# Two weight splits moved ahead of the last expert pair's outputs, and four value tiles loaded in one go

## The chip, the cores and the metric

One core of a Trainium2 chip runs the whole program: two transformer blocks in fp32, batch 1, 256 tokens, width 1024. The metric is the device time of one execution in microseconds (us). Five engines work side by side, each through its own list of instructions in order: TensorE (PE; PEld is its weight loads), VectorE (DVE), ScalarE (ACT), GpSimd (POOL) and SyncE (SP), which issues nearly all loads from HBM. They wait for each other, and for loads, on semaphores.

## The reference, cut to what matters

A first block of two layers (mixer, cross attention, experts, each followed by a layer norm), and a second block of two layers that starts with differential attention. The change lies at the two borders behind the experts: from layer 0's experts to layer 1's mixer (end A), and from layer 1's experts to the second block (end B).

```python
for layer in range(DEPTH):                       # DEPTH = 2
    mix = even_mixer(x, ...) if layer % 2 == 0 else odd_mixer(x, ...)     # odd: h = x @ w_in, ...
    x = layer_norm(ALPHA * x + mix, ln1_g, ln1_b)
    x = layer_norm(ALPHA * x + memory_cross_attention(x, mem, xq, xkv, xo), ln2_g, ln2_b)
    x = layer_norm(ALPHA * x + grouped_moe(x, router_w, router_bias, e_gate, e_up, e_down), ln3_g, ln3_b)

def grouped_moe(x, ...):                         # 16 experts, two chosen for each token
    for e in range(N_EXPERTS):
        he = jax.nn.silu(xt @ w_gate[e]) * (xt @ w_up[e])
        y = y + combine[:, e:e + 1] * (he @ w_down[e])

# second block, first layer
h = modulate(rmsnorm(x, norm1_g[i]), sh1, sc1)
hc = modulate(rmsnorm(xc, norm1_g[i]), csh1, csc1)
q, k, v = jnp.split(t @ w_in, 3, axis=-1)        # for t = hc and t = h, w_in of width 3 * 1024
```

## The kernel before

**Dense tiles.** All matrix products outside the experts are made nearly exact from three products of rounded halves (`parts`, L710 to L712): high by high, low by high, high by low. A weight matrix comes in tiles of 128x2048 fp32 (1 MB, two DMAs of 512 KB) into `raw`, which has four buffers (`RAW`). ScalarE copies a tile to `w_hi`, rounded (`split`, L1426), GpSimd subtracts that from `raw` in four pieces and writes `w_lo` (`lo`, L644), and TensorE then multiplies. `w_hi` and `w_lo` have three buffers each (`RING`). So tile n's copy needs tile n's load and TensorE's end of tile n - 3, and a load into a buffer of `raw` needs GpSimd's end of the tile that was there. ScalarE's list is written by hand: `ahead()`, called in many places, puts as many splits into it as are allowed, up to three tiles ahead of the product that is under way, and up to `limit`, the first tile behind the experts.

**Experts.** Sixteen experts run in eight pairs, 12 tiles of 1 MB for a pair (`MOE_TILES` = 96), in plain fp32 without a split. Their weights go through 14 buffers that lie in the memory of `w_hi` and `w_lo` (under the name `w_plain`), of `raw`, and of two further arrays, H and V. The last pair's up weights lie in the four buffers of `raw`, its down weights in H and V. The semaphore `used` counts tiles that TensorE is through with. For pair p TensorE makes gate, then pair p - 1's down product (L1176), then up (L1145), then pair p - 1's spread (L1188); the last pair's down and spread come at the end.

`outputs(p)` on ScalarE (L1602) copies a pair's down product out of PSUM, scaled, as the high half; VectorE makes the low half (L2622); `spread(p)` on TensorE (L1188) multiplies both with the slot map, which adds the pair's rows to the tokens'. After the last spread VectorE adds the residual and makes the layer norm (`residual_norm`, L2015 to L2033): full-width steps of 128x1024 at L2028 and L2033, two of each, with a square root on ScalarE (`norm`, L1471) between them.

**Behind the experts.** ScalarE's list goes on with `norm()`, whose first `ahead()` puts three splits there: dense tiles 0, 1 and 2 of the next part. At end B `rms()` follows (L1652, squares and their sums over the rows that the norm has made), and only then `tiles(4)`, whose `ahead()` makes the split of tile 3. TensorE's next product at end A needs the normalised X, transposed; at end B it is `gemm(2, at=1)` on the context, four tiles of values, which doesn't need X, only a free pair of PSUM banks (VectorE's first adds) and the tiles.

**Loads.** SyncE's list: the last pair's down weights, then `cols512`, two dense tiles, each waiting (`slot_wait`) until `used` tells that the expert tile in its buffer of `raw` is done. Then `modulation_columns` (L571), which waits for all 96 tiles of the experts, and behind it the other dense tiles (L457). At end A the order is the same, with a load of the context (L594) behind the wait.

The first lines of `split` are `n = c.get("split")`, `act.wait_ge(raw_landed[s % RAW], use ...)`, `act.wait_ge(tile_used, ...)`, and for the first three tiles behind the experts `act.wait_ge(gs[layer]["used"], MOE_TILES - 8)`.

Of the kernel before, what the change touches and what calls it, by code (L numbers as in the profile page):

```python
# [34 lines left out]
D = 1024  # L35
# [35 lines left out]
def gated_tiles(n_f):  # L71

    return n_f + n_f // 2
# [4 lines left out]
         + 7 + 5 + 2 * (4 + 8 + 4 + 4)  # L78
         + 12 + 4 + gated_tiles(F_FFN // P)
         + 6 + 4 + gated_tiles(F_FFN // P))  # L80


LAYER_TILES = (27, 25)
MOE_AT = (LAYER_TILES[0], LAYER_TILES[0] + LAYER_TILES[1])
# [18 lines left out]
def landed(s):  # L103

    kinds = [kind for kind, _ in SEQUENCE[s % RAW:s + 1:RAW]]
    later = max(0, s - len(SEQUENCE) + RAW) // RAW
    return 32 * (kinds.count("dense") + later) + 16 * kinds.count("ada")


def order_of(n):  # L110

    return n + ADA_BEFORE[min(n, MOE_AT[1])]
# [10 lines left out]
def gate_at(p):  # L123

    return 0 if p == 0 else PAIR_TILES * p - 4


def down_at(p):

    return PAIR_TILES * (p + 1) if p < PAIRS - 1 else MOE_TILES - 4  # L130
# [50 lines left out]
def build(nc, A, out):  # L181
    ctx = ExitStack()
    with ctx:
# [206 lines left out]
        diff_in, diff_out = A["diff_w_in_2"][0], A["diff_w_out_2"][0]  # L390
# [27 lines left out]
        for _, n, rows in mod_parts:  # L418
            loads.append((mod_sums[0][rows, :], bias[0, n]))
# [6 lines left out]
        def _(sp):  # L426
            c = Count()
# [22 lines left out]
            def load(pieces):  # L450

                n = c.get("tile")
                mods_until(ADA_BEFORE[min(n, MOE_AT[1])])
                slot = order_of(n) % RAW
                slot_wait(order_of(n))
                for dst, src in pieces(raw[:, slot, :]):
                    sp.dma_start(dst, src).then_inc(raw_landed[slot], 16)  # L457
                c.add("tile")

            def cols512(w, n0):  # L460

                for h in range(2):
                    def pieces(t, h=h):
                        v = t.rearrange("p (k n) -> p k n", n=512)
                        s = w[h * 512:(h + 1) * 512, n0:n0 + 512].rearrange("(k p) n -> p k n", p=P)
                        return [(v[:, 2 * j:2 * j + 2, :], s[:, 2 * j:2 * j + 2, :]) for j in range(2)]
                    load(pieces)
# [98 lines left out]
            def modulation_columns(layer):  # L566

                sp.wait_ge(gs[layer]["used"], MOE_TILES)
                sp.wait_ge(mod_out, 96 * (layer + 1))
                for cnd in range(2):  # L570
                    sp.dma_start(mod_staged[layer][48 * cnd:48 * cnd + 48, :], mods_rows[layer, cnd]).then_inc(mod_in, 16)  # L571
# [5 lines left out]
            def by256(w, n0, n1):  # L577
                for n in range(n0, n1, 256):
                    cols256(w, n)
# [6 lines left out]
            for layer in range(2):  # L586
                if layer == 0:
                    gemm(A["l0_w_in"], D, 1536)
                    cols256(A["l0_w_in"], 1536)
                    by256(A["l0_xkv"], 0, D)  # L590
                else:
                    cols512(A["l1_w_in"], 0)
                    modulation_columns(0)
                    sp.dma_start(HL, A["ctx_2"][0].rearrange("(t p) d -> p t d", p=P)).then_inc(x_landed, 16)  # L594
                    cols512(A["l1_w_in"], 512)
                    for _, n, rows in mod_parts:
                        sp.dma_start(mod_sums[1][rows, :], bias[1, n]).then_inc(bias_landed, 16)
                    pw = A["l1_pool_w"].rearrange("g (c p) d -> p g c d", p=P)
                    load(lambda t: [(t.rearrange("p (g c d) -> p g c d", g=4, c=2)[:, :, j, :], pw[:, :, j, :])
                                    for j in range(2)])  # L600
                gemm(A[f"l{layer}_w_out"], 0, D)
                if layer == 1:
                    by256(A["l1_xkv"], 0, D)
                gemm(A[f"l{layer}_xkv"], D, 2 * D)
                by256(A[f"l{layer}_xq"], 0, D)
                gemm(A[f"l{layer}_xo"], 0, D)
                moe(layer)

            cols512(diff_in, 2 * D)
            modulation_columns(1)  # L610
            cols512(diff_in, 2 * D + 512)
            by256(diff_in, D, 2 * D)
            by256(diff_in, 0, D)
            gemm(diff_in, 2 * D, 3 * D)
# [51 lines left out]
        def _(pe):  # L666
# [220 lines left out]
            def attention(n, s_groups, scores, n_chunks, pv, fill=None, queries_last=False):  # L887
# [18 lines left out]
                def prob(i, _):  # L906
                    return PB[:, i % 4, :] if s_groups == 1 else PB[:, 2 * (i % 2), :]
# [115 lines left out]
            def cross(layer):  # L1023
# [12 lines left out]
                def scores(i, _, bank):  # L1036
                    h, t = divmod(i, 2)
                    for j in range(2):
                        ins = pe.matmul(bank[:, 0:TOK], QT[:, 2 * h + j, t * P:(t + 1) * P], KT[:, 2 * h + j, 0:TOK],
                                        start=j == 0, stop=j == 1)  # L1040
                    return ins
# [367 lines left out]
        def _(act):  # L1409
            c = Count()  # L1410
            c.n["limit"] = MOE_AT[0]

            def split():

                n = c.get("split")
                i = c.i
                s = order_of(n)
                use = landed(s)
                act.wait_ge(raw_landed[s % RAW], use if i is None else i * (32 * LOOP_TILES // RAW) + use)
                if n >= RING:  # L1420
                    used = n - RING + 1
                    act.wait_ge(tile_used, used if i is None else i * LOOP_TILES + used)
                for layer in range(2):
                    if i is None and 0 <= n - MOE_AT[layer] < RING:
                        act.wait_ge(gs[layer]["used"], MOE_TILES - 8)
                nc.scalar.activation(w_hi[:, n % RING, :], raw[:, s % RAW, :], ACT.Copy).then_inc(hi_done, 1)  # L1426
                c.add("split")

            def ahead(more=RING):

                while c.get("split") < min(c.get("tile") + more, c.get("limit")):
                    split()
# [162 lines left out]
            def experts_gathered(layer):  # L1595


                g = gs[layer]

                def outputs(p):  # L1600
                    act.wait_ge(g["used"], down_at(p) + 4)
                    nc.scalar.activation(o_parts[0].rearrange("p (m n) -> p m n", m=2), PS[:, 6:8, :], ACT.Identity,  # L1602
                                         scale=st[:, p % 2, 0:1]).then_inc(g["o_hi"], 1)

                def gathered(p):
                    act.wait_ge(g["x_full"], p + 1)
                    nc.scalar.activation(xe[p % 2][:, 0:4, :], PS[:, 6, :].rearrange("p (k s) -> p k s", k=4), ACT.Copy)\
                        .then_inc(g["x_ready"], 1)

                def mapped(p):  # L1610
                    act.wait_ge(g["map_full"], p + 1)
                    nc.scalar.activation(st[:, p % 2, 0:1], PS[:, 4, TOK:TOK + 1], ACT.Copy)
                    nc.scalar.activation(slot_map[:, p % 2, :], PS[:, 4, 0:TOK], ACT.Copy).then_inc(g["map_ready"], 1)

                gathered(0)
                mapped(0)
                for p in range(PAIRS):
                    act.wait_ge(g["used"], gate_at(p) + 4)
                    if p:
                        act.wait_ge(g["h_ready"], p)  # L1620
                    nc.scalar.activation(hid_silu, PS[:, 4, :], ACT.Silu).then_inc(g["silu_done"], 1)
                    if p:
                        outputs(p - 1)
                    if p + 1 < PAIRS:
                        gathered(p + 1)
                        mapped(p + 1)
                outputs(PAIRS - 1)

            def experts_all(layer):


                g = gs[layer]
                for p in range(PAIRS):
                    act.wait_ge(g["used"], gate_at(p) + 4)
                    nc.scalar.activation(all_silu.rearrange("p (b n) -> p b n", b=4), PS[:, 4:8, :], ACT.Silu)\
                        .then_inc(g["silu_done"], 1)

            def o_bank():

                b = PS[:, 2 * (c.get("y") % 2), :]  # L1640
                c.add("y")
                return b
# [134 lines left out]
            for layer in range(2):  # L1777
# [93 lines left out]
                with act.If(most <= SLOTS):  # L1871
                    experts_gathered(layer)
                with act.Else():
                    experts_all(layer)
                assert c.get("tile") == c.get("split") == c.get("limit")
                c.n["limit"] = (MOE_AT[1], TOTAL)[layer]
                c.add("y", 2)
                norm()
# [1007 lines left out]
```

## Time and profile before

| | us |
|---|---|
| median of three runs | 2191.41 |
| lowest and highest of them | 2188.7, 2195.02 |
| span of the profiled execution, first to last instruction | 2187.5 |
| TensorE busy in it | 1962.1 (90%) |
| GpSimd busy | 1008.6 (46%) |
| VectorE busy | 746.8 (34%) |
| ScalarE busy | 737.2 (34%) |

The profiled execution has no time of its own but the span: 1.2 us below the lowest of the runs and 3.9 us below their median. Times in the trace are microseconds from the span's start. End A lies around 571 us, end B around 1081 us. Busy shares are averages over stages with different limits; what a wait costs is read from its stage, from the engine that is waited for last.

### The profile page before, as it was taken

The numbers are of one execution on the slowest core, as the hardware profiler recorded it, in microseconds if no ns is written. First come the engines' busy times: TensorE is split into PE (matmuls) and PEld (weight loads), VectorE is DVE, ScalarE is ACT, GpSimd is POOL, SyncE is SP. The second block draws the span as 40 slices with busy tenths as digits, with TensorE's granted clock in tenths as the row PEclk, the third lists the DMA queues.
The fourth block names the chain that finished last, engine by engine and source line by source line (L and its number), as shares of the span: only waits on it lengthen the run. The fifth ranks groups of instructions, "written<-read, shape, count | busy, mean of one in ns | idle before, by whom it ended". The sixth has DMA issues, their size and how long they took to land. (4 is left out here: it accounts for less than half of the span.)

```text
span 2187.5 us, 29236 instructions
## 1 busy us (share of the span) xinstructions
PE 1962.1 (90%) x11525; PEld 1488.9 (68%) x11525; DVE 746.8 (34%) x1336; ACT 737.2 (34%) x1026; POOL 1008.6 (46%) x784
## 2 busy tenths in 40 slices
PE   7879888999789997999887898999999997887998
PEld 5556654555367774554476686789988997767997
DVE  3453232111433133111244777821163214533112
ACT  3332320011233231111134545544364444444342
POOL 6326500000345630000174284088888886516886
PEclk9979998999899998999997998999999999998999
DMA  7535668999857649999953153056565665304662
GB/s 260 191 115 199 235 253 340 409 409 409 301 205 251 237 169 382 409 409 409 367 167 116 58 184 96 1 155 190 181 181 174 181 190 169 116 10 135 183 185 95
DMA packets 294981, 477.02 MB, mean 218 GB/s; under 512 B 16762, under 2 KB 196973, under 8 KB 294733
## 3 DMA queue, kind: packets, MB, share of 16 engines
q1 hardware_dynamic: 288812, 459.82, 59.5%
q10 hardware_dynamic: 6048, 15.53, 2.0%
q8 instruction: 84, 1.38, 0.3%
q14 instruction: 37, 0.30, 0.0%
HBM read 474.15 MB, written 1.15 MB: 217 GB/s over the span
## 5 line engine op out<-in xcount | busy, mean ns | idle before, releaser
L644 POOL TENSOR_TENSOR w_lo<-raw,w_hi 128x512 fp32r<-128x512 f32 x780 | 1008.4, 1327 | 1162.4 <-ACT w_hi L1426 1162.4
L710 PE MATMUL PS<-at_hi,w_hi 128*128 128x256 f32 x1680 | 488.4, 291 | 20.8 <-DVE at_lo L1935 16.9
L1426 ACT ACTIVATE w_hi<-raw 128x2048 fp32r<-128x2048 f32 x195 | 371.7, 1908 | 344.2 <-PE PS L712 335.8
L711 PE MATMUL PS<-at_lo,w_hi 128*128 128x256 f32 x1680 | 481.2, 286 | 0.0
L712 PE MATMUL PS<-at_hi,w_lo 128*128 128x256 f32 x1680 | 481.1, 286 | 0.0
L710 PEld LDWEIGHTS PS<-at_hi,w_hi 128*128 128x128 f32 x1680 | 328.7, 196 | 35.4 <-DVE at_lo L1935 16.3
L711 PEld LDWEIGHTS PS<-at_lo,w_hi 128*128 128x128 f32 x1680 | 328.7, 196 | 3.7 <-issue 2.6
L712 PEld LDWEIGHTS PS<-at_hi,w_lo 128*128 128x128 f32 x1680 | 328.3, 195 | 0.0
L710 PE MATMUL PS<-w_hi,at_hi 128*128 128x512 f32 (+1 forms) x480 | 192.6, 401 | 31.3 <-DVE at_lo L1935 13.7
L711 PE MATMUL PS<-w_lo,at_hi 128*128 128x512 f32 (+1 forms) x480 | 187.8, 391 | 0.0
L712 PE MATMUL PS<-w_hi,at_lo 128*128 128x512 f32 (+1 forms) x480 | 187.6, 391 | 0.0
L2259 DVE TENSOR_TENSOR PB<-PB,PS 128x256 f32<-128x256 f32 x66 | 27.8, 421 | 363.6 <-ACT PB L1513 363.4
L710 PEld LDWEIGHTS PS<-w_hi,at_hi 128*128 128x128 f32 x480 | 94.8, 198 | 67.7 <-issue 18.3
L712 PEld LDWEIGHTS PS<-w_hi,at_lo 128*128 128x128 f32 x480 | 94.4, 197 | 18.5
L711 PEld LDWEIGHTS PS<-w_lo,at_hi 128*128 128x128 f32 x480 | 95.1, 198 | 17.4 <-issue 0.2
L710 PE MATMUL PS<-w_hi,he_hi 128*128 128x512 f32 x264 | 103.2, 391 | 0.0
L711 PE MATMUL PS<-w_lo,he_hi 128*128 128x512 f32 x264 | 103.1, 390 | 0.0
L712 PE MATMUL PS<-w_hi,he_lo 128*128 128x512 f32 x264 | 102.7, 389 | 0.0
L1145 PE MATMUL PS<-w_plain_hi,KT 128*64 128x512 f32 x224 | 99.2, 593 | 2.0 <-issue 1.2
L678 PE MATMUL PS<-raw,spread_c 128*8 128x512 f32 x384 | 77.2, 700 | 26.1 <-DMA raw<-ada_w 24.6
L1145 PE MATMUL PS<-w_plain_lo,KT 128*64 128x512 f32 x224 | 99.5, 594 | 0.0
L2622 DVE SCALAR_TENSOR_TENSOR at_hi<-PS,st,at_hi 128x1024 fp32r<-128x1024 f32 x16 | 20.5, 1284 | 217.7 <-ACT at_hi L1602 217.7
(312 smaller groups left out, 2499.9 us busy)
## 6 DMA issues: line engine op xcount, KB each, us to landing
raw<-ffn_w_gu SPq DMA_DIRECT2D x132, 512.0 KB, 5.0
raw<-ada_w SPq DMA_DIRECT2D x64, 768.0 KB, 5.3
raw<-ffn_w_down SPq DMA_DIRECT2D x66, 512.0 KB, 4.1
raw<-l_e_up SPq DMA_DIRECT2D x48, 512.0 KB, 15.1
raw<-diff_w_in SPq DMA_DIRECT2D x48, 512.0 KB, 4.6
raw<-l_xkv SPq DMA_DIRECT2D x32, 512.0 KB, 5.6
w_plain_hi<-l_e_gate SPq DMA_DIRECT2D x32, 512.0 KB, 15.0
w_plain_lo<-l_e_gate SPq DMA_DIRECT2D x32, 512.0 KB, 15.3
```

The costliest lines, as they stand in the source:

```text
L644: ins = nc.gpsimd.tensor_tensor(w_lo[:, n % RING, part], raw[:, order_of(n) % RAW, part], w_hi[:, n % RING, part].bitcast(F32), ALU.subtract)
L678: ins = pe.matmul(mod_bank[32 * n:32 * n + 8, :], spread_c[:, a % MOD_TILES, :], raw[:, s % RAW, n * 512:(n + 1) * 512], start=a % MOD_TIL ...
L710: pe.matmul(dst, s_hi, m_hi, start=first, stop=False)
L711: pe.matmul(dst, s_hi, m_lo, start=False, stop=False)
L712: return pe.matmul(dst, s_lo, m_hi, start=False, stop=last)
L1145: ins = pe.matmul(PS[r, bank, :], xe[p % 2][:, 4 * h + k, r], tiles[e][:, k * 512:(k + 1) * 512], start=h == 0 and k == 0, stop=h == 1 and ...
L1426: nc.scalar.activation(w_hi[:, n % RING, :], raw[:, s % RAW, :], ACT.Copy).then_inc(hi_done, 1)
L2259: freed(dve.tensor_tensor(h, silu_buf[:, f % 2, :], b[:, TOK:2 * TOK], ALU.mult))
L2622: dve.scalar_tensor_tensor(o_parts[1].rearrange("p (m n) -> p m n", m=2), PS[:, 6:8, :], st[:, p % 2, 0:1], o_parts[0].bitcast(F32).rearra ...
```

## The change

ScalarE's splits of the first two dense tiles behind the experts (`EARLY_SPLITS` = 2) are written ahead of `outputs(PAIRS - 1)`, at both layers, in the branch for gathered experts that runs here as in the other one (`experts_all`). `split` is divided for that: `split_of(n)` makes the split of tile n, and the count is raised by two behind both branches. On SyncE, at end B alone, all four value tiles are loaded ahead of `modulation_columns(1)`; before, two were.

```diff
--- before.py
+++ after.py
@@ -78,6 +78,9 @@
          + 7 + 5 + 2 * (4 + 8 + 4 + 4)
          + 12 + 4 + gated_tiles(F_FFN // P)
          + 6 + 4 + gated_tiles(F_FFN // P))
+
+
+EARLY_SPLITS = 2
 
 
 LAYER_TILES = (27, 25)
@@ -606,9 +609,8 @@
                 gemm(A[f"l{layer}_xo"], 0, D)
                 moe(layer)
 
-            cols512(diff_in, 2 * D)
+            gemm(diff_in, 2 * D, 3 * D)
             modulation_columns(1)
-            cols512(diff_in, 2 * D + 512)
             by256(diff_in, D, 2 * D)
             by256(diff_in, 0, D)
             gemm(diff_in, 2 * D, 3 * D)
@@ -1412,7 +1414,11 @@
 
             def split():
 
-                n = c.get("split")
+                split_of(c.get("split"))
+                c.add("split")
+
+            def split_of(n):
+
                 i = c.i
                 s = order_of(n)
                 use = landed(s)
@@ -1424,7 +1430,6 @@
                     if i is None and 0 <= n - MOE_AT[layer] < RING:
                         act.wait_ge(gs[layer]["used"], MOE_TILES - 8)
                 nc.scalar.activation(w_hi[:, n % RING, :], raw[:, s % RAW, :], ACT.Copy).then_inc(hi_done, 1)
-                c.add("split")
 
             def ahead(more=RING):
 
@@ -1624,6 +1629,8 @@
                     if p + 1 < PAIRS:
                         gathered(p + 1)
                         mapped(p + 1)
+                for n in range(EARLY_SPLITS):
+                    split_of(MOE_AT[layer] + n)
                 outputs(PAIRS - 1)
 
             def experts_all(layer):
@@ -1634,6 +1641,8 @@
                     act.wait_ge(g["used"], gate_at(p) + 4)
                     nc.scalar.activation(all_silu.rearrange("p (b n) -> p b n", b=4), PS[:, 4:8, :], ACT.Silu)\
                         .then_inc(g["silu_done"], 1)
+                for n in range(EARLY_SPLITS):
+                    split_of(MOE_AT[layer] + n)
 
             def o_bank():
 
@@ -1873,6 +1882,7 @@
                 with act.Else():
                     experts_all(layer)
                 assert c.get("tile") == c.get("split") == c.get("limit")
+                c.add("split", EARLY_SPLITS)
                 c.n["limit"] = (MOE_AT[1], TOTAL)[layer]
                 c.add("y", 2)
                 norm()
```

ScalarE at end B, from the last pair's silu (L1621, L1626 in the changed kernel) on; the rows between the branches (L1635, L1642) belong to `experts_all`, which doesn't run here. `l1_used` is the count of expert tiles, `raw_landed0` that of loads into a buffer of `raw`. Before:

```order
L1621 ACTIVATE PB<-PS 128x512 [waits l1_h_ready,l1_used]
L1602 ACTIVATE at_hi<-PS,st 128x1024 [waits l1_used] x2
L1871 UNCONDITIONAL_BRANCH
L1635 ACT_TABLE_LOAD
L1635 ACTIVATE QT<-PS 128x2048 [waits l1_used] x8
L1873 UNCONDITIONAL_BRANCH
L1426 ACTIVATE w_hi<-raw 128x2048 [waits l1_used,tile_used,raw_landed0]
L1426 ACTIVATE w_hi<-raw 128x2048 [waits l1_used,tile_used,raw_landed1]
L1426 ACTIVATE w_hi<-raw 128x2048 [waits l1_used,tile_used,raw_landed2]
```

The two outputs copies (x2, of pairs 6 and 7) stood next to each other, and all three splits behind both. Now:

```order
L1626 ACTIVATE PB<-PS 128x512 [waits l1_h_ready,l1_used]
L1607 ACTIVATE at_hi<-PS,st 128x1024 [waits l1_used]
L1432 ACTIVATE w_hi<-raw 128x2048 [waits l1_used,tile_used,raw_landed0]
L1432 ACTIVATE w_hi<-raw 128x2048 [waits l1_used,tile_used,raw_landed1]
L1607 ACTIVATE at_hi<-PS,st 128x1024 [waits l1_used]
L1880 UNCONDITIONAL_BRANCH
L1642 ACT_TABLE_LOAD
L1642 ACTIVATE QT<-PS 128x2048 [waits l1_used] x8
...
L1882 UNCONDITIONAL_BRANCH
L1432 ACTIVATE w_hi<-raw 128x2048 [waits l1_used,tile_used,raw_landed2]
```

Two splits, each with its wait for its tile's load, stand between the outputs copies of pairs 6 and 7 (the other branch, whose own two splits stand at the dots, is not taken); the third split stands where it was. At end A the list is changed in the same way.

SyncE at end B, from the last pair's down weights in V on. Before:

```order
L540 DMA V<-l_e_down 128x1024 x4
L457 DMA raw<-diff_w_in 128x2x512 x4
L571 DMA QT<-mods_d 48x128 x2
L457 DMA raw<-diff_w_in 128x2x512 x4
L457 DMA raw<-diff_w_in 128x4x256 x16
```

Now:

```order
L543 DMA V<-l_e_down 128x1024 x4
L460 DMA raw<-diff_w_in 128x2x512 x8
L574 DMA QT<-mods_d 48x128 x2
L460 DMA raw<-diff_w_in 128x4x256 x16
L460 DMA raw<-diff_w_in 128x2x512 x8
```

The four DMAs of value tiles 2 and 3 stand ahead of the modulation columns, whose wait is for all expert tiles. The last row of eight is there before too, behind the sixteen.

## Rows read from the trace of the kernel before

**Rows 1.** The page: its first line.

```profile
span 2187.5 us, 29236 instructions
```

**Rows 2.** Timeline of ScalarE, end B; columns: start us, us, engine, line, op, out<-in, count, [idle before, releaser].

```profile
1081.48 1.11 ACT L1602 ACTIVATE at_hi<-PS,st 128x1024 fp32r<-128x1024 f32 x1 [18.79 <-PE PS L1176]
...
1107.15 3.71 ACT L1426 ACTIVATE w_hi<-raw 128x2048 fp32r<-128x2048 f32 x2 [0.16 <-issue]
```

**Rows 3.** Timeline of ScalarE, end A.

```profile
571.63 1.11 ACT L1602 ACTIVATE at_hi<-PS,st 128x1024 fp32r<-128x1024 f32 x1 [18.65 <-PE PS L1176]
...
581.41 1.91 ACT L1426 ACTIVATE w_hi<-raw 128x2048 fp32r<-128x2048 f32 x1 [5.07 <-DMA raw<-l_w_in]
```

**Rows 4.** Timeline of TensorE, both ends: last down product, spread, first and fourth tile.

```profile
567.93 3.65 PE L1176 MATMUL PS<-V,KT 128*64 128x512 f32 x16 [0.91 <-DMA V<-l_e_down]
574.11 2.11 PE L1188 MATMUL PS<-at_hi,at_lo 128*128 128x512 f32 x8 [2.53 <-DVE at_hi L2622]
...
1083.97 3.51 PE L1188 MATMUL PS<-at_hi,at_lo 128*128 128x512 f32 x8 [2.56 <-DVE at_hi L2622]
1090.13 0.47 PE L710 MATMUL PS<-w_hi,at_hi 128*128 128x512 f32 x1 [2.65 <-POOL w_lo L644]
...
1114.14 0.80 PE L710 MATMUL PS<-w_hi,at_hi 128*128 128x512 f32 x1 [5.82 <-POOL w_lo L644]
```

**Rows 5.** Timeline of GpSimd: three tiles at end A, three at end B, the fourth.

```profile
574.62 18.72 POOL L644 TENSOR_TENSOR w_lo<-raw,w_hi 128x512 fp32r<-128x512 f32 x12 [273.45 <-ACT w_hi L1426]
...
1084.47 17.89 POOL L644 TENSOR_TENSOR w_lo<-raw,w_hi 128x512 fp32r<-128x512 f32 x12 [273.97 <-ACT w_hi L1426]
...
1109.14 6.18 POOL L644 TENSOR_TENSOR w_lo<-raw,w_hi 128x512 fp32r<-128x512 f32 x5 [6.78 <-ACT w_hi L1426]
```

**Rows 6.** Timeline of VectorE: full-width norm steps; another norm, end A, end B.

```profile
312.56 1.28 DVE L2033 SCALAR_TENSOR_TENSOR X<-X,mv,PRM 128x1024 f32<-128x1024 f32 x1
...
585.13 1.44 DVE L2033 SCALAR_TENSOR_TENSOR X<-X,mv,PRM 128x1024 f32<-128x1024 f32 x1
...
587.22 1.55 DVE L2028 SCALAR_TENSOR_TENSOR X<-X,hs,PRM 128x1024 f32<-128x1024 f32 x1
...
589.01 1.98 DVE L2033 SCALAR_TENSOR_TENSOR X<-X,mv,PRM 128x1024 f32<-128x1024 f32 x1
...
1096.67 2.32 DVE L2033 SCALAR_TENSOR_TENSOR X<-X,mv,PRM 128x1024 f32<-128x1024 f32 x1
...
1099.64 1.57 DVE L2028 SCALAR_TENSOR_TENSOR X<-X,hs,PRM 128x1024 f32<-128x1024 f32 x1
...
1101.45 2.00 DVE L2033 SCALAR_TENSOR_TENSOR X<-X,mv,PRM 128x1024 f32<-128x1024 f32 x1
```

**Rows 7.** Windows: length, busy PE, PEld, DVE, ACT, POOL, PEclk, DMA share, GB/s.

```profile
312.50:313.90 1.40, 1.40 (x15) 0.21 (x6) 1.33 (x3) 0.00 (x0) 0.00 (x0) 1.00 1.04 410
```

**Rows 8.** Timeline of SyncE: second DMAs of tiles 0 and 1, end B; tile 1, end A.

```profile
1066.42 0.47 SPq L457 DMA_DIRECT2D raw<-diff_w_in  x1
...
1069.09 0.47 SPq L457 DMA_DIRECT2D raw<-diff_w_in  x1
...
558.42 2.35 SPq L457 DMA_DIRECT2D raw<-l_w_in  x1
```

**Rows 9.** DMA issues, same three in order: out<-in, engine, op, count, KB, us to landing.

```profile
raw<-diff_w_in SPq DMA_DIRECT2D x1, 512.0 KB, 13.8
...
raw<-diff_w_in SPq DMA_DIRECT2D x1, 512.0 KB, 13.7
...
raw<-l_w_in SPq DMA_DIRECT2D x1, 512.0 KB, 14.6
```

**Rows 10.** Windows: one microsecond of end B, as the loads run out.

```profile
1081.00:1082.00 1.00, 0.41 (x2) 0.00 (x0) 0.00 (x0) 0.52 (x1) 0.00 (x0) 1.00 0.14 55
```

**Rows 11.** Windows: the last spread at end A and at end B.

```profile
574.10:576.30 2.20, 2.11 (x8) 1.43 (x8) 0.00 (x0) 2.20 (x2) 1.68 (x2) 1.00 0.91 361
...
1083.95:1087.50 3.55, 3.51 (x8) 2.27 (x8) 0.00 (x0) 2.25 (x2) 3.03 (x3) 0.55 1.00 365
```

## The prediction

> **What bounds the kernel now.** I read first the page's span [rows 1], then both ends of the expert stage on ScalarE, TensorE and VectorE, engine by engine, and last the loads. The change touches two places of about 20 us: end A, behind layer 0's experts, and end B, behind layer 1's. At both the chain is the same. ScalarE copies the last pair's outputs (L1602) when the last expert matmul is done, at 571.63 and 1081.48 [rows 2, 3]. VectorE makes the low half (L2622), TensorE spreads it into the token rows (L1188, from 574.11 and 1083.97) [rows 4], and VectorE normalises the result (L2015 to L2033). At end A the next thing is TensorE's transposes of X. At end B it is longer: ScalarE's sum of squares (L1652) of the rows that the norm has made, only then its split of the fourth dense tile at 1107.15 [rows 2], then GpSimd's low half, and TensorE's first matmul of that tile at 1114.14 after 5.82 us of waiting [rows 4]. So at end B the three tiles ahead of it are not what decides: TensorE waits 2.65 us for the first tile's low half at 1090.13 [rows 4], but whatever it gains there it gives back in front of tile four.
>
> Two more things are to be seen. GpSimd subtracts for the first three dense tiles from 574.62 for 18.72 us, and from 1084.47 for 17.89 us [rows 5], beside the whole norm. And VectorE's 128x1024 steps are longer there (1.44 to 2.32 us) than in a norm with GpSimd idle (1.28 us) [rows 6, 7].
>
> **The change, part by part.**
>
> *1. Splits ahead of the outputs.* Two copies are moved in front of L1602 on an in-order engine. What waits behind them is the outputs copy, and behind it VectorE, TensorE and the norm. The copies can't start before their tiles are in. The second DMA of the first tile at end B was issued at 1066.42 and took 13.8 us: 1080.2. The second DMA of the second tile was issued at 1069.09 and took 13.7: 1082.8. At end A the same DMA was issued at 558.42 and took 14.6: 573.0 [rows 8, 9]. These issue times aren't touched by the change. The first tile's copy (1.91 us [rows 3]) is therefore over (1080.2 + 1.9 = 1082.1) before the second tile is in, and the second tile's copy runs from 1082.8 at end B, from 573.0 at end A. Two copies in a row take 3.71 us [rows 2], so 1.85 each. The outputs then start at 1084.65 instead of 1081.48 (+3.15), and at 574.85 instead of 571.63 (+3.2). This is the main term: the copies are put where ScalarE looks idle, but what it would copy isn't there yet.
>
> That the tile is that late is not what the traffic alone suggests: in the microsecond from 1081 the DMA engines are only 0.14 busy, as if all had landed by then [rows 10]. The landing row says 1082.8, and I take that. The Trainium skill's page DMA: Bandwidth & Descriptors (section on why a DMA increments its semaphore by 16 and not by 1) states that a DMA's parts finish independently and that only the full count means that all has landed; a share of 0.14, about two engines of 16, agrees with that. Were the end of the traffic the landing, each delay would be 1.7 us smaller and the sum of both ends about 1.2 us instead of 4.6.
>
> *2. Clock of the spread.* The eight spread matmuls took 2.11 us at end A and 3.51 us at end B [rows 4]; the granted clock was 1.00 in the one stretch and 0.55 in the other [rows 11], so 2.4 GHz and mostly 1.2 GHz, both after about 2.5 us of idle TensorE. With 5.7 us of idleness ahead of it, end A's spread may be as slow as end B's: 0 to +1.4 us. I take +1.4, since the longer idle time is nearer to the slow row. End B is slow already: 0.
>
> *3. GpSimd's subtractions move forward.* With the first copy done at 572.4 and 1082.1, GpSimd starts 2.2 us earlier at each end. Alone, one of its instructions takes about 1.24 us (five in 6.18 [rows 5]), a tile of four 5.0 us. End B: first tile to 1087.1, second 1087.1 to 1092.3, third to about 1098. The norm there starts 3.15 us later. Its first 128x1024 step, whose end comes before 1098, still has GpSimd beside it; the three behind it (1096.67 + 3.15 = 1099.8 and on) don't: 2.32, 1.57 and 2.00 become 1.28 each [rows 6], -2.05 us. End A: third tile's copy stays at 581.41 [rows 3], because its load isn't moved there; GpSimd is done with it near 589. The last three steps were 1.44, 1.55 and 1.98 [rows 6] and, with the delay in, start near 589.7 (585.13 + 3.2 + 1.4): -1.1 us. The first step stays as it is at both ends. Bounds: 0, if GpSimd ends a little later than I work out, and -1.1 and -2.05.
>
> *4. Four value tiles at once.* SyncE issues tiles three and four when the last up matmuls free their buffers instead of behind the wait for all experts at 1081.48. The small loads of the modulation columns (L571) now queue behind 2 MB; TensorE asks for them (L959) only after all value and key tiles of this block, and nothing else is issued between. Tile three is in earlier, but ScalarE's copy of it comes after the outputs anyway and GpSimd reaches it only at 1092, and tile four's copy waits for the sum of squares, not for its load. So 0 on the path. The cover is the norm; without it TensorE could gain at most the 2.65 us in front of tile one. Below zero: the 2 MB stand behind tile two in the same queue, 0; if they were interleaved with it, up to the 2.6 us that lie between the landings of two tiles (1080.2 and 1082.8), at end B alone.
>
> *Sum.* End A: 3.2 + 1.4 - 1.1 = +3.5. End B: 3.15 + 0 - 2.05 = +1.1. Together +4.6 us on a span of 2187.5 [rows 1], so 2192.1. The median of the runs shown (2191.41) is 3.9 us above this span, so the forecast is **2196.0 us**. Nothing behind the two places gives it back: what follows is started by TensorE's progress, layer 1's expert loads too, whose buffers are freed by dense tiles. Without the slow spread it is 2194.6; with the slow spread and the relief halved 2197.6. That is this case's own range.
>
> A difference of 0.3% (6.6 us) is about what a measurement here can tell from no change.
>
> **Rivals.**
>
> *Slower, no relief:* the delay is paid in full, and GpSimd's third tile still runs beside the norm's later steps. It decides in steps of VectorE at L2033: if GpSimd is still at the third tile when the first L2033 starts (near 589.7 and 1099.8), the next steps are as long as before. Against it speaks a margin of about 1.7 us at end B, for it one of only 0.7 us at end A, and that GpSimd's own instructions are longer beside the norm (18.72 us for twelve, against 12 x 1.24 = 14.9 alone [rows 5]). Price: 3.2 + 1.4 + 3.15 = +7.8, so **2199.2**, 0.35% slower.
>
> *Faster, no delay:* the second tile is in about 3.3 us earlier relative to the experts' last matmul than the landing rows say, so the outputs aren't held. Then the relief is all that is left: -1.1 at end A, and at end B 2.05 plus, for the first step, at most what the second gives (2.32 - 1.28 = 1.04): -4.2, so **2187.2**, 0.19% faster. Against it: at end A TensorE waits for the last expert load (0.91 us at 567.93 [rows 4]), which stands ahead in the same queue, so load and matmul shift together.
>
> *The splits gain nothing and cost nothing:* the landing is about at the end of the traffic, delay 1.5 us each, end A's spread at 2.4 GHz, and the relief as above: 3.0 - 3.15, about 0, so 2191.2.
>
> A rule against this change stands in the Trainium skill, page TensorE: Matmul & The Clock Gate, section on what's actually happening: the clock is set by how busy the array has been recently. By it both spreads, behind the longer wait, would be slow, as I took them; by the fast row alone the sum would be 3.2 instead of 4.6. No row of this trace shows a spread after a longer wait.
>
> **How the numbers follow.** Forecast 0.55; slower without relief 0.24; no delay 0.08; neither gain nor cost 0.08; something that no row shows 0.05. The time is the forecast's, 2196.0. The range leaves out the faster rival's end and little of the slower one: with the spread of the runs shown (2188.7 to 2195.0, 3 us to either side) it is 2189.5 to 2201.5. More than 6.6 us slower: most of the slower rival (0.19), the forecast's upper edge with that spread (0.06), and half of the unseen: 0.27. More than 6.6 us faster needs the faster rival and a lucky measurement, or the unseen: 0.05. The rest, 0.68, is within 0.3%.
>
> **What will show it.** In the changed kernel the two copies should stand at about 570.5 and 573.0, and 1080.2 and 1082.8, the second ended by the DMA of its tile, and the outputs copy near 574.9 and 1084.7. If the outputs are where they were, step 1 is wrong and with it the forecast. The spread at end A should take up to 3.5 us. The last three 128x1024 steps of both norms should be near 1.28 us; if not, the slower rival holds. TensorE's fourth tile at end B should start near 1115 plus what end A added, and its wait in front of the first tile should no longer name GpSimd.

## The result, and the profile after

The changed kernel took 2196.07 us (median of 20 runs, 2189.3 to 2201.01), the kernel before 2190.76 (20 runs, 2185.1 to 2196.77). The ratio is 1.0027, 95% interval 1.0017 to 1.0036: 5.9 us slower (3.7 to 7.9; here and below, a ratio in us is the ratio less one, times 2190). The forecast of 2196.0 and its reason hold; two of its terms were mis-sized.

The page of the changed kernel, its first line (before: [rows 1]):

```profile
span 2191.1 us, 29236 instructions
```

One execution differs from the next by several us in places that the change doesn't touch: the last down product starts at 565.25 here and at 567.93 before [rows 4]. So both ends are read from the start of that product on, and the same distances are taken in the other runs below.

Timeline of ScalarE, end A and end B (start, us, engine, line, operation, out<-in, count, [idle before, releaser]); before: [rows 2, 3]:

```profile
567.76 1.91 ACT L1432 ACTIVATE w_hi<-raw 128x2048 fp32r<-128x2048 f32 x1 [17.77 <-DMA raw<-l_w_in]
570.34 1.91 ACT L1432 ACTIVATE w_hi<-raw 128x2048 fp32r<-128x2048 f32 x1 [0.67 <-DMA raw<-l_w_in]
572.15 1.10 ACT L1607 ACTIVATE at_hi<-PS,st 128x1024 fp32r<-128x1024 f32 x1
...
1081.83 1.91 ACT L1432 ACTIVATE w_hi<-raw 128x2048 fp32r<-128x2048 f32 x1 [17.39 <-DMA raw<-diff_w_in]
1084.54 1.91 ACT L1432 ACTIVATE w_hi<-raw 128x2048 fp32r<-128x2048 f32 x1 [0.80 <-DMA raw<-diff_w_in]
1086.36 1.10 ACT L1607 ACTIVATE at_hi<-PS,st 128x1024 fp32r<-128x1024 f32 x1
1087.35 1.90 ACT L1432 ACTIVATE w_hi<-raw 128x2048 fp32r<-128x2048 f32 x1
```

Each early copy is released by the DMA of its tile, the second one last, and the outputs copy stands right behind it. Timeline of TensorE, last down product, spread and what follows (before: [rows 4]):

```profile
565.25 3.65 PE L1178 MATMUL PS<-V,KT 128*64 128x512 f32 x16 [1.20 <-DMA V<-l_e_down]
574.62 3.78 PE L1190 MATMUL PS<-at_hi,at_lo 128*128 128x512 f32 x8 [5.71 <-DVE at_hi L2632]
...
597.48 0.49 PE L712 MATMUL PS<-w_hi,at_hi 128*128 128x512 f32 x1
...
1079.37 3.60 PE L1178 MATMUL PS<-V,KT 128*64 128x512 f32 x16
1088.82 3.78 PE L1190 MATMUL PS<-at_hi,at_lo 128*128 128x512 f32 x8 [5.85 <-DVE at_hi L2632]
1094.32 0.80 PE L712 MATMUL PS<-w_hi,at_hi 128*128 128x512 f32 x1 [1.72 <-DVE X L2025]
1116.35 0.80 PE L712 MATMUL PS<-w_hi,at_hi 128*128 128x512 f32 x1 [3.63 <-POOL w_lo L646]
```

The outputs start 6.90 us (572.15 - 565.25) and 6.99 us behind the last down product, against 3.70 and 3.67 before [rows 2 to 4]: held by 3.2 and 3.3 us. The spread comes after 5.7 and 5.85 us of idle TensorE and is slow at both ends. At end B the wait in front of the first dense tile no longer names GpSimd, and the fourth tile still waits 3.63 us.

Timeline of VectorE, the full-width norm steps at end A and end B (before, without the first step of each norm: [rows 6]), and of GpSimd, three tiles at each end (before: [rows 5]):

```profile
582.18 2.22 DVE L2038 SCALAR_TENSOR_TENSOR X<-X,hs,PRM 128x1024 f32<-128x1024 f32 x1
587.53 1.28 DVE L2043 SCALAR_TENSOR_TENSOR X<-X,mv,PRM 128x1024 f32<-128x1024 f32 x1
...
589.48 1.28 DVE L2038 SCALAR_TENSOR_TENSOR X<-X,hs,PRM 128x1024 f32<-128x1024 f32 x1
590.99 1.28 DVE L2043 SCALAR_TENSOR_TENSOR X<-X,mv,PRM 128x1024 f32<-128x1024 f32 x1
...
1097.11 1.36 DVE L2038 SCALAR_TENSOR_TENSOR X<-X,hs,PRM 128x1024 f32<-128x1024 f32 x1
1100.88 1.28 DVE L2043 SCALAR_TENSOR_TENSOR X<-X,mv,PRM 128x1024 f32<-128x1024 f32 x1
...
1102.82 1.28 DVE L2038 SCALAR_TENSOR_TENSOR X<-X,hs,PRM 128x1024 f32<-128x1024 f32 x1
1104.34 1.28 DVE L2043 SCALAR_TENSOR_TENSOR X<-X,mv,PRM 128x1024 f32<-128x1024 f32 x1
```

```profile
569.75 15.78 POOL L646 TENSOR_TENSOR w_lo<-raw,w_hi 128x512 fp32r<-128x512 f32 x12 [270.66 <-ACT w_hi L1432]
...
1083.81 15.81 POOL L646 TENSOR_TENSOR w_lo<-raw,w_hi 128x512 fp32r<-128x512 f32 x12 [272.61 <-ACT w_hi L1432]
```

GpSimd is done at 585.5 and 1099.6, and every one of these steps that starts behind that takes 1.28 us.

**Both ends in all runs.** "Untouched" are the ends at which the lists of ScalarE and TensorE are those of before up to the spread, in whichever kernel (the base with small tiles, below, among them). The distances run from the start of the last down product, at end A to TensorE's first dense product, at end B to its fourth dense tile. Kernels with the fourth tile's split moved are left out at end B.

| end | kernels | spread, us | distance, us | mean |
|---|---|---|---|---|
| A, untouched | seven | 2.11 to 3.61, mean 2.87 | 28.29 to 29.32 | 28.85 |
| A, two early splits | changed; A alone (two runs) | 3.78, 3.78, 3.72 | 32.23, 31.76, 32.75 | 32.25 |
| A, one early split | one | 3.78 | 29.97 | |
| A, hold alone | one | 3.56 | 33.44 | |
| B, untouched | five (spread: seven) | 2.10 to 3.60, mean 2.69 | 35.96 to 36.34 | 36.12 |
| B, two early splits | changed; B alone | 3.78, 3.78 | 36.98, 38.22 | 37.60 |
| B, one early split | one | 3.78 | 35.53 | |
| B, hold alone | one | 3.78 | 39.81 | |

By these means, of three traces and of two, two early splits cost 3.4 us at end A and 1.5 us at end B (0.9 and 2.1 in the two), 4.9 in all, inside the interval of the runs.

### The profile page after: what moved, and what is told of

Same layout as the page of the kernel before. It is cut to its first block and busy times, and to the rows that moved or that the text cites. A ratio compares the mean times of both kernels' runs of the same rounds, so it can differ in the third digit from the quotient of the medians.

```text
span 2191.1 us, 29236 instructions
## 1 busy us (share of the span) xinstructions
PE 1961.7 (90%) x11525; PEld 1488.7 (68%) x11525; DVE 745.2 (34%) x1336; ACT 737.5 (34%) x1026; POOL 1003.8 (46%) x784
```

## Experiments: the parts alone

All diffs in this part and the next two are against the changed kernel unless another is named.

**Loads alone** (against the kernel before).

```diff
-            cols512(diff_in, 2 * D)
+            gemm(diff_in, 2 * D, 3 * D)
             modulation_columns(1)
-            cols512(diff_in, 2 * D + 512)
```

> The kernel before with SyncE's change alone: four value tiles loaded ahead of the modulation columns at end B, ScalarE's list as it was. My theory (step 4 of the prediction): nothing on the path, 0 us, within 1 us either way; the third tile's copy no longer names a load. Rival: the 2 MB in front of the modulation columns or beside the last loads cost 1.5 us or more, and are then a part of what the changed kernel lost.

Ratio 1.0004 (0.9992 to 1.0016), +0.9 us (-1.8 to +3.5). ScalarE's three splits at end B run in one row, 5.50 us, without a load named; TensorE starts the first tile half a microsecond earlier (11.80 us behind the last down product, 12.32 before) and the fourth at 36.34 (36.33 before). By the trace there is no cost and no gain at end B; the runs alone don't exclude the rival's 1.5 us.

**Early splits at one end.** `EARLY_SPLITS` becomes a pair, one count for each layer: (2, 0) and (0, 2); a third kernel has (2, 0) and SyncE's order of before.

```diff
-EARLY_SPLITS = 2
+EARLY_SPLITS = (2, 0)
...
-                for n in range(EARLY_SPLITS):
+                for n in range(EARLY_SPLITS[layer]):
...
```

> The changed kernel with the early splits behind layer 0's experts only (end A). My theory: end A carries most of the loss: +3.5 us against the kernel before by the prediction, up to +4.0 by the changed kernel's trace, where the end of that norm came 3.96 us later. Rival: the loss is made at end B, and this kernel stays within 1.5 us of the kernel before.

> The early splits behind layer 0's experts only, SyncE's order as before, so that end A stands alone. The earlier run of end A with the new loads gave +8.3 us on five runs, its trace only +2.8 us at TensorE's first dense product. My theory: end A costs +3.1 to +4 us, the larger part of the changed kernel's loss. Rival: end A alone costs the whole of the loss or more, +6 us or above, by something behind the place that I looked at.

> The changed kernel with the early splits behind layer 1's experts only (end B). My theory: the outputs copy 3.2 us later, all four full-width norm steps at 1.28 us, so +0.6 us (by the changed kernel's trace) to +1.1 us (by the prediction). Rival: the delay is not given back, +3 us.

End A with the new loads: 1.0038 (1.0023 to 1.0053), +8.3 us, on five runs only. With the old loads: 1.0021 (1.0007 to 1.0035), +4.6 us. End B: 1.0009 (0.9995 to 1.0024), +2.0 us. End A carries the larger part by the distances, as worked out; the intervals of the runs overlap. That the first of these lies above the whole change is not explained by its trace: end A is 31.76 there, like the others, and its untouched end B 35.96. The second, whose interval (+1.5 to +7.7) holds the expected +3.1 to +4 and part of the rival's range too, doesn't repeat it.

The end B kernel shows what remains of chance in this place. Its full-width norm steps, from VectorE's timeline:

```profile
1100.31 2.67 DVE L2038 SCALAR_TENSOR_TENSOR X<-X,hs,PRM 128x1024 f32<-128x1024 f32 x1
1105.40 1.29 DVE L2043 SCALAR_TENSOR_TENSOR X<-X,mv,PRM 128x1024 f32<-128x1024 f32 x1
```

The first step took 2.67 us beside GpSimd where the changed kernel's took 1.36, and the fourth tile came 1.2 us later than there. The steps behind it are at 1.28 or 1.29 us in both. My expectation of 1.28 us for all four steps was wrong for the first.

**One early split.**

```diff
-EARLY_SPLITS = 2
+EARLY_SPLITS = 1
```

> The changed kernel with one early split at each end instead of two. The first tile lands at about 570.4 and 1080.2 in the clock of the trace of before, so its copy is over at 572.3 and 1082.1 and the outputs wait only 0.7 and 0.6 us. My theory: GpSimd's work is 2 us earlier all the same, so the last norm steps keep their 1.28 us: -0.4 us at end A (+1.0 if the spread there is slow), -1.5 to -2.4 us at end B; together -2.8 to -0.5 us against the kernel before. Rival (the early copies as such cost, not the second tile's late landing): half of the changed kernel's loss, +2 to +3 us.

1.0011 (1.0002 to 1.002), +2.4 us (0.4 to 4.4): the rival's number, and a miss. The hold is as expected (outputs 4.35 and 4.25 us behind the down product, +0.65 and +0.58). What the expectation had for end A alone, and there only as a possibility, is in TensorE's timeline, the two spreads:

```profile
571.24 3.78 PE L1190 MATMUL PS<-at_hi,at_lo 128*128 128x512 f32 x8 [3.16 <-DVE at_hi L2632]
...
1083.26 3.78 PE L1190 MATMUL PS<-at_hi,at_lo 128*128 128x512 f32 x8 [3.11 <-DVE at_hi L2632]
```

About 0.6 us more of waiting, and both spreads ran at 3.78, against 2.87 and 2.69 in the mean of the untouched ends. And the relief is smaller, since without the long hold the norm starts while GpSimd is still at work: at end B its steps took 1.64, 2.31, 1.28 and 1.28 us. By the distances it is +1.1 at end A and -0.6 at end B, 0.5 in all, at the lower end of the runs' interval. The rival's mechanism, that copies ahead of the outputs cost as such, is tested next.

## Experiments: what holds, and what is given back

**The landing as the cause.** The first two dense tiles at both ends are loaded to an eighth of their columns, in the kernel before and in the changed one. In the second, all four value tiles still stand ahead of the modulation columns, as in the changed kernel, in its diff and its trace: "SyncE's order of before" in its expectation is wrong.

```diff
-            def cols512(w, n0):
+            def cols512(w, n0, wide=512):
...
-                        return [(v[:, 2 * j:2 * j + 2, :], s[:, 2 * j:2 * j + 2, :]) for j in range(2)]
+                        return [(v[:, 2 * j:2 * j + 2, 0:wide], s[:, 2 * j:2 * j + 2, 0:wide]) for j in range(2)]
...
-                    cols512(A["l1_w_in"], 0)
+                    cols512(A["l1_w_in"], 0, 64)
...
-            gemm(diff_in, 2 * D, 3 * D)
+            cols512(diff_in, 2 * D, 64)
+            cols512(diff_in, 2 * D + 512)
             modulation_columns(1)
```

> The kernel before with only an eighth of the columns of the first two dense tiles loaded at both ends (the rest of these two tiles keeps what lay there, so the products made from them are not the reference's). It is the base for the next kernel. Both theories: these tiles weren't what the chain waited for, so between -1.5 us (the loads behind them come earlier) and 0.

> The changed kernel with the same two tiles cut to an eighth of their columns at both ends (so the same part of the computation is changed), and SyncE's order of before. My theory (it is the landing of the second tile that holds the outputs): both early copies are over before the last down product, the outputs copy is back at its old place of 3.7 us behind that product's start, the norm steps are at 1.28 us: -3 to -4 us against the kernel with the small tiles alone, and 6 to 9 us faster than the changed kernel. Rival (copies in front of the outputs cost as such): not faster than the kernel with the small tiles alone.

The base: 1.0011 (0.9995 to 1.0026). With the early splits: 0.9989 (0.9974 to 1.0004), 4.8 us less than the base by the ratios (2.75 by the medians, 2187.04 and 2189.79), with overlapping intervals, and by the ratios 8.3 us below the changed kernel, clear of its interval. Timeline of ScalarE in the latter, both ends:

```profile
571.05 3.71 ACT L1433 ACTIVATE w_hi<-raw 128x2048 fp32r<-128x2048 f32 x2 [15.15 <-DMA raw<-l_w_in]
574.67 1.09 ACT L1608 ACTIVATE at_hi<-PS,st 128x1024 fp32r<-128x1024 f32 x1
...
1084.40 3.71 ACT L1433 ACTIVATE w_hi<-raw 128x2048 fp32r<-128x2048 f32 x2 [15.64 <-DMA raw<-diff_w_in]
1088.02 1.09 ACT L1608 ACTIVATE at_hi<-PS,st 128x1024 fp32r<-128x1024 f32 x1
```

The same two copies in the same place, and the outputs are held by 0.1 to 0.4 us (3.82 and 4.03 behind the down product's start). So it is the landing of the tiles that makes the hold, not the copies: the rival falls by the trace, and by the 8.3 us. That this kernel is faster than its base is not shown by the runs. Two parts of my expectation fall too. The copies were not over before the last down product: they still waited for the loads and began 0.2 and 0.4 us behind its start. And at end A the last two norm steps were still 1.56 and 1.97 us, because the third tile's split waits for its own load (8.85 us idle) and GpSimd works on it beside them. By the distances the gain is at end B alone (33.54 against 36.12; at end A 29.45 against 28.85).

**The hold without the relief** (against the kernel before). ScalarE repeats the outputs copy three times, unannounced, ahead of the real one.

```diff
                     act.wait_ge(g["used"], down_at(p) + 4)
+                    for _ in range(3 if p == PAIRS - 1 else 0):
+                        nc.scalar.activation(o_parts[0].rearrange("p (m n) -> p m n", m=2), PS[:, 6:8, :],
+                                             ACT.Identity, scale=st[:, p % 2, 0:1]).then_inc(act_step, 1)
+                        c.add("own")
+                        act.wait_ge(act_step, 1 + c.get("own"))
```

> The kernel before with the last pair's outputs copy made four times in a row at both ends, of which only the last is announced: a hold of about 3.4 us on ScalarE at the place where the early splits stood, without any earlier work for GpSimd. My theory (the hold costs its length, the slower spread about 0.8 us more at each end, and GpSimd's earlier end is what gave some of it back in the changed kernel): +8.4 us against the kernel before, with norm steps as long as before. Rival (the relief of VectorE's steps is worth nothing on the path): the same as the changed kernel, +4.5 us.

1.0036 (1.002 to 1.0052), +7.9 us (4.4 to 11.4); by the distances +4.6 and +3.7, so 8.3. VectorE's norm steps at end B:

```profile
1094.16 2.06 DVE L2033 SCALAR_TENSOR_TENSOR X<-X,hs,PRM 128x1024 f32<-128x1024 f32 x1
1098.62 2.33 DVE L2038 SCALAR_TENSOR_TENSOR X<-X,mv,PRM 128x1024 f32<-128x1024 f32 x1
1101.61 1.58 DVE L2033 SCALAR_TENSOR_TENSOR X<-X,hs,PRM 128x1024 f32<-128x1024 f32 x1
1103.42 1.97 DVE L2038 SCALAR_TENSOR_TENSOR X<-X,mv,PRM 128x1024 f32<-128x1024 f32 x1
```

With norm and GpSimd both 3.4 us later, the last three steps are those of [rows 6] to 0.03 us. The distances of the changed kernel, with nearly the same hold (3.2 and 3.3 us against 3.4), are 1.2 and 2.8 us shorter (1.6 at end B in the kernel with end B alone): that is, by these single traces, what GpSimd's earlier work gives back. The runs alone (+7.9 and +5.9, with overlapping intervals) don't separate the two.

## Experiments: a faster version

**The fourth tile first** (against the kernel before). At end B the split of the fourth tile goes ahead of the sums of squares.

```diff
+                tiles(1)
                 rms()
                 prm()
                 c.add("y", 2)
-                tiles(4)
+                tiles(3)
```

> The kernel before, with ScalarE's split of the fourth dense tile at end B written ahead of the sums of squares instead of behind them; nothing else is changed. My theory (what bounds end B is that split, not the three ahead of it): TensorE's wait of 5.8 us in front of the fourth tile goes, -5 us (-6 to -3.5). Rival: the sums of squares, or a later tile, are late next and take it back, 0 to -1.5 us.

0.998 (0.9968 to 0.9992), -4.4 us. Timeline of ScalarE, split and first sum of squares, and of GpSimd, four tiles in one row where [rows 5] has three and a gap:

```profile
1102.52 1.92 ACT L1426 ACTIVATE w_hi<-raw 128x2048 fp32r<-128x2048 f32 x1 [0.86 <-PE PS L712]
1107.92 1.06 ACT L1652 ACTIVATE PT<-X 128x1024 f32<-128x1024 f32 x1 [3.48 <-DVE hs L2140]
```

```profile
1087.57 24.31 POOL L644 TENSOR_TENSOR w_lo<-raw,w_hi 128x512 fp32r<-128x512 f32 x16 [273.89 <-ACT w_hi L1426]
```

The copy fits into time in which ScalarE waited for VectorE, and TensorE's wait in front of the fourth tile is gone from its timeline. What bounded end B was this split, as the prediction's first part read it.

**With the loads, and with one early split at end B.** The same edit on the loads alone; then with `EARLY_SPLITS = (0, 1)` as well.

> The kernel before with the fourth tile's split ahead of the sums of squares and, as the changed kernel has it, four value tiles loaded at once; no early splits. My theory: the gain of the fourth tile's split (measured at -4.4 us) and the 0.6 us that TensorE waited less in front of the first tile when the loads alone were changed: -5 us. Rival: four tiles at once collide with something as soon as end B is shorter, -3 us or less.

> As the kernel with the four loads and the fourth tile's split, and one early split behind layer 1's experts (end B) too; end A as before. With one early split at both ends, TensorE's fourth tile at end B came 0.7 us earlier than before by the trace, and with the fourth tile's split the first one is what is left. My theory: GpSimd 2 us earlier makes -5.5 us in all. Rival (the outputs are held 0.6 us and the spread is always slow then, +0.9 us): no better than without the early split, -4 us.

0.9977 (0.9962 to 0.9992), -5.0 us, and 0.9965 (0.9953 to 0.9978), -7.7 us. Both beat both kernels. That the loads add to the fourth tile's split, or the early split to the loads, is not shown, since the intervals overlap. The traces speak rather against the early split's theory: with it TensorE's first dense product at end B starts 11.94 us behind the last down product, without it 11.80.

**TensorE kept busy ahead of the spread** (against the last of these).

```diff
                 down(PAIRS - 1)
+                for j in range(12):
+                    pe.transpose(PS[:, 5, j % 4 * P:(j % 4 + 1) * P], hid[:, j % 4 * P:(j % 4 + 1) * P], ident[:, :])
                 spread(PAIRS - 1).then_inc(g["y_full"], 1)
```

> The kernel with one early split at end B, four value tiles at once and the fourth tile's split ahead (measured at -7.7 us), and twelve transposes of 128x128 more on TensorE between the last down product and the last spread, at both ends, into a bank that nobody reads (four such took 0.60 us behind each pair, so 1.8 us of the idle 2.5 to 3.1). In seven traces each of the unchanged place the spread took 2.1 to 3.6 us, and behind the longer waits 3.5 to 3.8. My theory (the idle array ahead of it is what makes the spread slow): the spread takes about 2.1 us at both ends, and the whole gains 0.8 us at end A and 1.4 at end B, -9 to -10 us. Rival (the spread is slow for another reason, its operands or the loads beside it): it stays at 2.1 to 3.8 us, and the whole at -7.7 us.

Timeline of TensorE, both ends:

```profile
571.31 1.53 PE L1211 MATMUL PS<-ident,PB 128*128 128x128 f32 x12
573.91 2.11 PE L1190 MATMUL PS<-at_hi,at_lo 128*128 128x512 f32 x8 [1.07 <-DVE at_hi L2635]
...
1084.36 1.53 PE L1211 MATMUL PS<-ident,PB 128*128 128x128 f32 x12
1087.57 2.11 PE L1190 MATMUL PS<-at_hi,at_lo 128*128 128x512 f32 x8 [1.68 <-DVE at_hi L2635]
```

Windows of the two spreads in this kernel, then in the changed one (length, busy PE, PEld, DVE, ACT, POOL, PEclk, DMA share, GB/s; before: [rows 11]):

```profile
573.90:576.05 2.15, 2.11 (x8) 1.43 (x8) 0.00 (x0) 2.15 (x2) 1.63 (x2) 1.00 0.83 337
1087.55:1089.70 2.15, 2.11 (x8) 1.42 (x8) 0.00 (x0) 1.44 (x2) 2.15 (x3) 1.00 0.63 225
```

```profile
574.60:578.45 3.85, 3.78 (x8) 2.48 (x8) 0.00 (x0) 0.84 (x1) 3.85 (x5) 0.50 1.07 417
1088.80:1092.65 3.85, 3.78 (x8) 2.48 (x8) 0.00 (x0) 1.74 (x2) 3.85 (x4) 0.50 0.72 234
```

With work in front of it the spread ran at a granted clock of 1.00 (2.4 GHz) at both ends, with the same operands and with loads beside it; in the changed kernel the clock was 0.50 (1.2 GHz) throughout. That leaves the idle array, as far as one trace can show it. Five untouched places were as fast (2.10 to 2.14 us), so the case rests on end B, where TensorE was idle for 3.1 us without the transposes: all ten places with 3.1 to 6.0 us took 3.50 us or more. The Trainium skill's page TensorE: Matmul & The Clock Gate (What's actually happening) says that the clock follows how busy the array has been recently, and these windows agree. The whole took 0.9965 (0.9951 to 0.9979), -7.7 us; the interval (-10.7 to -4.6) holds the expected -9 to -10 as well. Against the kernel without the transposes the runs show no gain, though the distance at end A is 28.26 and there 29.21.

## Why the prediction was right, point by point

- *Step 1, the hold:* +3.2 and +3.15 predicted, +3.2 and +3.3 measured, and the cause is the second tile's landing, as the small tiles show. Taking the landing rows [rows 9] and not the end of the traffic [rows 10] was the choice that mattered; the rival built on the other reading stays refuted.
- *Step 2, the spread's clock:* mis-sized in both places. I took +1.4 at end A and 0 at end B, from one trace. The fast spread of end A and the slow one of end B [rows 4, 11] were each one draw of an untouched place that gave 2.1 to 3.6 us in seven traces. Against their means the slow spread is 0.9 us longer at end A and 1.1 at end B: 2.0 us instead of 1.4. That is its length and not yet its price. Among the untouched ends the distance at end A is 28.3 to 28.4 us with a spread of up to 2.62 and 29.2 to 29.3 with 2.81 to 3.61; at end B it is 36.0 with a spread of up to 3.26 and 36.3 with 3.51 and 3.60. So in an untouched end a longer spread is paid only in part, and steps 2 and 3, which the prediction added as if each had its own price, meet in VectorE's steps (rows behind this list).
- *Step 3, the relief:* right for the last three steps, -1.1 and -2.05 predicted, 1.28 us each measured at both ends. The first step is a matter of phase: 2.22 us at end A and 1.36 at end B in the changed kernel, 2.67 in the kernel with end B alone. Before it was 1.89 and 2.28 us, so in the one trace of the changed kernel it adds 0.3 at end A and takes 0.9 at end B, where the prediction left it as it was.
- *Step 4, the loads:* 0 predicted, +0.9 (-1.8 to +3.5) measured.
- *Sum:* +3.5 and +1.1 predicted, +3.4 and +1.5 by the distances, +5.9 (3.7 to 7.9) by the runs. The errors of steps 2 and 3 partly cancel, so the forecast's closeness is better than its terms. That it meets the median to 0.1 us is luck besides: it stands on the median of three runs, 2191.41, where twenty gave 2190.76, and the medians lie 5.3 us apart where 4.6 was forecast.
- *The rivals* now have measured prices. "Slower, no relief" was put at +7.8, and the hold alone measured +7.9 (4.4 to 11.4). "Faster, no delay" was put at -4.2, and the small tiles measured -2.4 (-5.7 to +0.9), without relief at end A. "Neither" would have needed an earlier landing.

Timeline of VectorE in the kernel before, the first step of the norm at end A and end B (step 3):

```profile
580.00 1.89 DVE L2028 SCALAR_TENSOR_TENSOR X<-X,hs,PRM 128x1024 f32<-128x1024 f32 x1
...
1091.98 2.28 DVE L2028 SCALAR_TENSOR_TENSOR X<-X,hs,PRM 128x1024 f32<-128x1024 f32 x1
```

And one small step behind the norm at end B (step 2), in the kernel before, then in the kernel with end A alone and the new loads, where end B is untouched:

```profile
1103.55 0.16 DVE L2149 TENSOR_SCALAR affA<-modcol 128x8 f32<-128x8 f32 x1
```

```profile
1110.41 1.04 DVE L2159 TENSOR_SCALAR affA<-modcol 128x8 f32<-128x8 f32 x1
```

Before, behind a spread of 3.51 us, the step comes 1.2 us after GpSimd's end (1102.4); in the other, behind one of 2.14 us, it comes 1.0 us ahead of that end (1111.4). In three untouched ends with the norm done before GpSimd it took 1.04 to 1.07 us, in two with the norm done after it 0.16. That gives most of the shorter spread's gain away before the fourth tile's split.

Still open: 1 us lies between the distances and the runs of the changed kernel, which is inside the interval.

## What to carry to other kernels

Before work is moved into an engine's idle time, read from the landing rows when its operands are there: an in-order engine passes the wait on to all that stands behind the moved work. Then look past the tiles that wait visibly to the one that decides; here one split, moved by a few instructions, was worth 4 us where two moved splits, with the new loads, cost 6. A clock or phase term read from one trace is one draw, so take it from several places of the same kind.

## What the runs showed of the hardware

- The spread of eight matmuls took 2.10 to 3.61 us in 14 untouched places, behind about 2.5 us of idle TensorE, and 3.50 to 3.78 us in all ten places with 3.1 to 6.0 us of idleness; with 1.1 and 1.7 us, 2.11; the two places with 2.6 and 2.8 us (the small tiles with early splits) gave 3.55 and 2.14. I had expected the clock to matter at one end only.
- Beside GpSimd's subtractions a 128x1024 step of VectorE with two operands in SBUF took from its own 1.28 us up to 2.67, an excess of up to 1.39, about one instruction of GpSimd (1.24 us alone, 1.56 in the mean of twelve beside the norm [rows 5]), and nearly the same excess came back when both were shifted together (2.33, 1.58, 1.97 against 2.32, 1.57, 2.00). The Trainium skill's page SBUF — State Buffer (Who interferes with whom) says that a VectorE instruction with two SBUF inputs contends with a GpSimd instruction that reads SBUF, and that the contention is an exclusive lock; these rows agree with that. That the price of a meeting is set by phase and not by a share is how I read the first steps, 1.28 to 2.67 us beside GpSimd in different traces; no run moves the phase alone.
